# A three-stage network, expert layer: coefficients made row by row, V's gathers 2 rows behind U's, rings of five and eleven

## The chip, the cores and the metric

The kernel runs on one core of one Trainium2 chip. The metric is the device time of one execution in microseconds, the median of several. A second figure, the span, is the time from the first to the last recorded instruction of the one execution that the hardware profiler took.

## What is computed

The network has two layers over 640 tokens of width 1024 (128 of a prompt, 512 of a sample). Each layer mixes the tokens (a matrix memory, a gated delta rule, an attention) and then applies a product-key retrieval over 16,384 one-neuron experts. The change touches the second part alone:

```
def _peer(h, wq, keys, u, v):
    ...
        q = (xi @ wq).reshape(P_TOKBLOCK, P_HEADS, 2, P_DQ // 2)
        s = jnp.einsum('nhcd,hckd->nhck', q, keys).astype(F32)
        sv, si = lax.top_k(s, P_TOPK)
        ...
        fv, fi = lax.top_k(cand, P_TOPK)
        eidx = jnp.take_along_axis(cidx, fi, -1)
        gw = jax.nn.softmax(fv, -1)
        ue = jnp.take(u, eidx, axis=0)
        ve = jnp.take(v, eidx, axis=0)
        act = jax.nn.gelu(jnp.einsum('nd,nhkd->nhk', xi, ue).astype(F32), approximate=False)
        return jnp.einsum('nhk,nhkd->nd', gw * act, ve.astype(F32))
```

For every token and each of 8 heads, 16 experts are chosen; the token's dot product with each expert's row of U goes through a gelu, is weighted by a softmax share, and scales the expert's row of V. The sum over 128 experts is the token's result.

## The kernel before, in words

The expert stage (`stage_experts`, L1872 on) runs once in each of the two layers. Tokens lie on the 128 partitions, in NT = 5 tiles. A group `i` is one tile and one head, so there are NG = 40 groups; a group has 16 rows `s`, one for each chosen expert. A row `n = 16 i + s` (640 in a layer) is: a gather of 128 rows of U, 4 KB each and 512 KB together (L1937, into `ub`), a dot product on VectorE (L1998, into `x_dots`), a gather of the 128 rows of V (L1937, into `vb`), a diagonal matrix of the row's coefficients made on ScalarE from the identity (L2121, into `x_diags`), and a product of that diagonal with the V rows on TensorE, added up in two PSUM banks over the tile's 128 rows (L2201; it shows as four matmul records a row).

The order of the work is written out by hand, one program for each engine:

- GpSimd issues all gathers in one queue. U of row n and V of row n - 24 alternate (LAG = 24). `ub` and `vb` have 6 buffers each (RING): U of row n waits for the dot product of row n - 6, V of row n for the product of row n - 6.
- VectorE does the 16 dot products of group i (`dot_row`) and between them, in pieces, the routing of group i + 2 (`route`, L1950 to L1993: top 16 of the scores, of their sums, and the expert numbers). After row 2 of group i it makes the coefficients of group i - 1 (`coefs`). `norm(t)`, two operations of 128 x 1024 (L2032, L2035), makes the input of tile t; tile 0's stands before the loop, those of tiles 1 to 4 after row 15 of groups 0 to 3. `close(t)`, four operations (L2014, L2015), adds a finished tile to the residual; it stands at row 8 of group 10, 18, 26 and 34, and after the last product.
- ScalarE waits for the coefficients of group i, makes its 16 diagonals (up to 10 ahead, DRING), then runs the gelu of group i + 1 over 16 columns at once (L2078), the exponentials of group i + 2 (L2074) and an evacuation of a query (L2084).
- TensorE has, for each row, one sixteenth of the query product of group i + 5 (L2167; QAHEAD = 5), then the row's product (L2201); the scores of a later group at row 3 (L2178) and the transposes of a tile's input at row 6 of groups 1 to 4 (L2142).

```
for n in range(PTOP * NG + LAG):
    if n < PTOP * NG:
        gather(n, table_u, ub, u_in, x_dot)
    if n >= LAG:
        gather(n - LAG, table_v, vb, v_in, x_vmm)
```

Ahead of the loops SyncE loads keys, query weights and the scale and shift rows of the norm (L1913 to L1920); `norm_scale` lies in two buffers of `vb`, `norm_shift` in one of `vb`, `gt` and `x_shift`.

## Time and profile before

| what | us |
|---|---|
| median of 3 runs | 6194.45 (6184.83 to 6211.83) |
| the profiled execution | 6189.54 |
| its span | 6187.9 |
| TensorE busy | 5143.1 (83%) |
| VectorE busy | 3376.1 (55%) |
| GpSimd busy | 3261.6 (53%) |
| ScalarE busy | 1400.2 (23%) |

The expert stage's gathers run from 1372 to 3079 us and from 4455 to 6163 us of the span, a little over half of it. The shares of the whole span therefore mix this stage with others in which GpSimd does little; they have to be read by stretches of time. In the listings PE is TensorE's matmuls, PEld its weight loads, DVE VectorE, ACT ScalarE, POOL GpSimd; L1937 is a line of the kernel, and a square bracket at the end of a row is the idle time of the engine just before, with what ended it.

### The profile page before, as it was taken

The page shows a single profiled execution, that of the slowest core. Times are in us where ns is not written, and L with a number is a line of the kernel's source. Part 1 is how long each engine was busy: PE and PEld are TensorE (multiplying, and loading weights), DVE is VectorE, ACT ScalarE, POOL GpSimd, SP SyncE. Part 2 cuts the span into 40 slices and gives each one's busy share as a digit, 9 for nine tenths or more (in the row PEclk, how much of TensorE's full clock was granted, in tenths as well). Part 3 has the DMA queues.
Part 4 walks back from the last instruction along what each step waited for, and adds up shares of the span by engine and source line. Part 5 has one row for each costly group of instructions (what it writes and reads, how often), then busy time and mean ns, then how long its engine had stood idle before and what let it go on. Part 6 is the DMA issues. An engine that isn't in the chain of part 4 may idle for free. (4 is left out here: it accounts for less than half of the span.)

```text
span 6187.9 us, 68929 instructions
## 1 busy us (share of the span) xinstructions
PE 5143.1 (83%) x24692; PEld 3509.2 (57%) x24692; DVE 3376.1 (55%) x7407; ACT 1400.2 (23%) x3148; POOL 3261.6 (53%) x3126
## 2 busy tenths in 40 slices
PE   6978898986888888887769788989768888887887
PEld 5767888973444444443357678889734444443432
DVE  3355552137666666666333655521476666666663
ACT  2132232121222212222122312421112222212221
POOL 2223420227777777777621234202277777777775
PEclk8888998998999999999978889989899999999999
DMA  4310012239999999999933100122499999999998
GB/s 144 123 44 8 1 42 65 77 128 341 409 405 404 401 405 407 402 404 383 354 134 117 44 8 1 42 65 79 137 361 409 407 406 400 403 407 372 407 404 345
DMA packets 505582, 1530.52 MB, mean 247 GB/s; under 512 B 56674, under 2 KB 153650, under 8 KB 502932
## 3 DMA queue, kind: packets, MB, share of 16 engines
q0 software_dynamic: 370112, 1343.53, 55.4%
q1 hardware_dynamic: 132468, 180.39, 8.8%
q8 instruction: 202, 3.31, 0.2%
q10 hardware_dynamic: 2656, 2.11, 0.1%
q14 instruction: 144, 1.18, 0.1%
HBM read 1520.75 MB, written 5.09 MB: 247 GB/s over the span
## 5 line engine op out<-in xcount | busy, mean ns | idle before, releaser
L2201 PE MATMUL pb<-vb,x_diags 128*128 128x512 f32 x5120 | 2494.2, 611 | 633.5 <-DMA vb<-in_p_v,x_idx 617.4
L1998 DVE CUSTOM_DVE_ANT_0 ub<-ub,h 128x1024 f32<-128x1024 f32 x1280 | 1567.6, 1225 | 1073.6 <-DMA ub<-in_p_u,x_idx 1063.2
L2201 PEld LDWEIGHTS pb<-vb,x_diags 128*128 128x128 f32 x5120 | 872.8, 189 | 1533.6 <-issue 1304.5
L1937 POOL DMA_INDIRECT ub<-in_p_u,x_idx x1280 | 1293.3, 1010 | 486.4 <-issue 362.5
L1937 POOL DMA_INDIRECT vb<-in_p_v,x_idx x1280 | 1288.0, 1006 | 412.0 <-issue 261.5
L2167 PEld LDWEIGHTS pb<-h2T,Wq 128*128 128x128 f32 x2560 | 459.7, 192 | 501.6 <-issue 499.6
L2121 ACT ACTIVATE x_diags<-identity,x_coefs 128x128 f32<-128x128 f32 x1280 | 415.8, 392 | 546.5 <-PE pb L2201 491.1
L2167 PE MATMUL pb<-h2T,Wq 128*128 128x128 f32 x2560 | 471.4, 276 | 1.4 <-ACT h2T L2095 1.4
L244 PE MATMUL pb<-e_Whi,hS_hi 128*128 128x256 f32 x1280 | 381.7, 298 | 38.3 <-DVE e_Wlo L1819 38.3
L245 PE MATMUL pb<-e_Wlo,hS_hi 128*128 128x256 f32 x1280 | 359.8, 281 | 0.0
L246 PE MATMUL pb<-e_Whi,hS_lo 128*128 128x256 f32 x1280 | 359.4, 281 | 0.0
L2084 ACT ACTIVATE x_qT<-pb 128x256 f32<-128x256 f32 x80 | 30.6, 383 | 1335.9 <-PE pb L2167 1335.9
L1828 DVE TENSOR_TENSOR e_sg<-e_sg,pb 128x256 f32<-128x256 f32 x120 | 50.5, 421 | 442.2 <-PE pb L1769 442.2
L1524 POOL TENSOR_TENSOR g_AM<-g_AtW,con 128x512 f32<-128x512 f32 x120 | 177.9, 1500 | 184.5 <-PE pb L1577 135.8
L244 PEld LDWEIGHTS pb<-e_Whi,hS_hi 128*128 128x128 f32 x1280 | 242.5, 189 | 42.1 <-DVE e_Wlo L1819 39.1
L245 PEld LDWEIGHTS pb<-e_Wlo,hS_hi 128*128 128x128 f32 x1280 | 242.6, 190 | 3.1
L246 PEld LDWEIGHTS pb<-e_Whi,hS_lo 128*128 128x128 f32 x1280 | 241.5, 189 | 0.0
L1857 POOL TENSOR_TENSOR mg<-mg,e_sg 128x256 f32<-128x256 f32 x80 | 87.7, 1097 | 273.1 <-DVE e_sg L1828 273.1
L1854 POOL COPY mg<-e_sg 128x256 f32<-128x256 f32 x40 | 32.7, 817 | 366.1 <-DVE e_sg L1828 366.1
L1587 PE MATMUL pb<-g_Tt,g_EX 128*128 128x128 f32 x960 | 176.9, 278 | 0.0
L1577 PE MATMUL pb<-g_Tv,g_AM 128*128 128x128 f32 x960 | 145.0, 303 | 33.9 <-POOL g_AM L1524 33.9
L2090 ACT ACTIVATE x_sc<-pb 128x256 f32<-128x256 f32 x80 | 30.7, 383 | 609.4 <-PE pb L2178 607.6
(407 smaller groups left out, 8086.8 us busy)
## 6 DMA issues: line engine op xcount, KB each, us to landing
adaW<-in_ada_w SPq DMA_DIRECT2D x40, 1024.0 KB, 10.7
e_Wg<-in_w_in SPq DMA_DIRECT2D x24, 1024.0 KB, 6.1
ub<-in_p_u,x_idx POOLq DMA_INDIRECT x1280, 7.2
vb<-in_p_v,x_idx POOLq DMA_INDIRECT x1280, 7.2
m_W<-in_w_in SPq DMA_DIRECT2D x16, 1024.0 KB, 5.8
Wq<-in_p_wq SPq DMA_DIRECT2D x8, 2048.0 KB, 17.0
g_W<-in_w_in SPq DMA_DIRECT2D x10, 1024.0 KB, 5.4
yT<-in_ada_w SPq DMA_DIRECT2D x8, 1024.0 KB, 5.5
```

Source lines behind the costliest of these rows:

```text
L244: mm(out, lhs(0, k), rhs(0, k), start=(k == 0), stop=False)
L245: mm(out, lhs(0, k), rhs(1, k), start=False, stop=False)
L246: last = mm(out, lhs(1, k), rhs(0, k), start=False, stop=(k == n_k - 1))
L1524: G.tensor_tensor(v4(AM[d][:, :]), v4(AtW[d][:, :]), lvlT(d, j), ALU.mult).then_inc(g_atm, 1)
L1577: last = mm(B[1][:, sl(h)], AM[d][:, sl(h)], Tv[d][:, sl(h)], start=True, stop=True)
L1587: last = mm(B[3][:, sl(h)], EX[d][:, sl(h)], Tt[d][:, sl(h)], start=True, stop=True)
L1857: G.tensor_tensor(dst, dst, sg[:, i % 4, :], ALU.add).then_inc(e_ad, 1)
L1937: G.indirect_dma_start(ring[:, n % RING, :], None, table, bass.IndirectOffsetOnAxis(ap=idx[:, i % LIVE, s:s + 1], axis=0)).then_inc(in_[n ...
L1998: V.tensor_tensor_reduce(out=ub[:, n % RING, :], in0=ub[:, n % RING, :], in1=h2[:, t, :], scale=1.0, scalar=0.0, op0=ALU.mult, op1=ALU.add ...
L2121: S.activation(diag[:, n % DRING, :], ident[:, :], ACT.Copy, scale=coef[:, i % LIVE, s:s + 1]).then_inc(x_diag, 1)
L2167: last = mm(pb[4 + i % 2][:, c * P:(c + 1) * P], Wq[:, k, (2 * h + c) * P:(2 * h + c + 1) * P], hT[:, k, t * P:(t + 1) * P], start=(k == 0 ...
L2201: last = mm(pb[2 * (t % 2) + j][:, :], diag[:, n % DRING, :], vb[:, n % RING, 512 * j:512 * j + 512], start=(h == 0 and s == 0), stop=(h = ...
```

## The change

- V's gathers run 2 rows behind U's in place of 24. U has 5 buffers, V has 11. A diagonal has 4 buffers in place of 10.
- ScalarE makes each row's coefficient by itself (`coef_row`): gelu of one column, multiplication by the share, diagonal. VectorE's `coefs` is replaced by `shares`, which divides a group's exponentials by their sum, for group i + 1 at row 2 of group i. The exponentials of a group are taken at row 12 on ScalarE.
- The norms of tiles 1 to 3 stand ahead of the first dot product, that of tile 4 behind it. Their scale and shift rows for the sample lie in V's last two buffers, and V's gather 9 waits for the fifth norm. The load of `gt` no longer waits for the norms.
- Transposed inputs are kept for two tiles in place of five; the transposes of tile t + 1 stand in group 8t + 3 and use the PSUM banks of the next tile's sum. Queries are made 4 groups ahead in place of 5. `close(t)` stands at row 8 of group 8(t + 1).

The diff without the lines that name semaphores:

```diff
...
-RING = 6
-DRING = 10
+URING, RING = 5, 11
+DRING = 4
...
-AHEAD, QAHEAD = 2, 5
-LAG = 24
+AHEAD, QAHEAD = 2, 4
+TURN_AT = PH - QAHEAD - 1
+LAG = 2
...
 def stage_experts(l, h2, Wq, kT, vb):
...
-    u_in = [sem(f"u_in{i}") for i in range(RING)]
+    u_in = [sem(f"u_in{i}") for i in range(URING)]
...
-        ub = sb(st, "ub", [P, RING, DM])
+        ub = sb(st, "ub", [P, URING, DM])
...
-        shift = sb(st, "x_shift", [P, DM])
...
-        norm_scale, norm_shift = (vb[:, 2, :], gt[:, :]), (vb[:, 3, :], shift[:, :])
+        norm_scale, norm_shift = (vb[:, 2, :], vb[:, RING - 2, :]), (vb[:, 3, :], vb[:, RING - 1, :])
...
             @block.sync
             def _(sp):
...
-                sp.wait_ge(n_h, NT)
...
             @block.gpsimd
             def _(pool):
-                def gather(n, table, ring, in_, used):
+                def gather_u(n):
...
+                    if n >= URING:
+                        pool.wait_ge(x_dot, n - URING + 1)
+                    G.indirect_dma_start(ub[:, n % URING, :], None, table_u,
+                                         bass.IndirectOffsetOnAxis(ap=idx[:, i % LIVE, s:s + 1], axis=0)).then_inc(u_in[n % URING], 16)
...
+                def gather_v(n):
+                    i, s = n // PTOP, n % PTOP
...
-                        pool.wait_ge(used, n - RING + 1)
-                    elif n == 0 and table is table_v:
+                        pool.wait_ge(x_vmm, n - RING + 1)
+                    elif n == 0:
...
-                    G.indirect_dma_start(ring[:, n % RING, :], None, table,
-                                         bass.IndirectOffsetOnAxis(ap=idx[:, i % LIVE, s:s + 1], axis=0)).then_inc(in_[n % RING], 16)
+                    elif n == RING - 2:
+                        pool.wait_ge(n_h, NT)
+                    G.indirect_dma_start(vb[:, n % RING, :], None, table_v,
+                                         bass.IndirectOffsetOnAxis(ap=idx[:, i % LIVE, s:s + 1], axis=0)).then_inc(v_in[n % RING], 16)
...
-                        gather(n, table_u, ub, u_in, x_dot)
+                        gather_u(n)
...
-                        gather(n - LAG, table_v, vb, v_in, x_vmm)
+                        gather_v(n - LAG)
...
             @block.vector
             def _(dve):
...
                 def dot_row(i, s):
...
-                    dve.wait_ge(u_in[n % RING], 16 * (n // RING + 1))
-                    V.tensor_tensor_reduce(out=ub[:, n % RING, :], in0=ub[:, n % RING, :], in1=h2[:, t, :], scale=1.0, scalar=0.0,
+                    dve.wait_ge(u_in[n % URING], 16 * (n // URING + 1))
+                    V.tensor_tensor_reduce(out=ub[:, n % URING, :], in0=ub[:, n % URING, :], in1=h2[:, t, :], scale=1.0, scalar=0.0,
...
-                def coefs(i):
+                def shares(i):
...
-                    dve.wait_ge(x_gelu, i + 1)
-                    V.scalar_tensor_tensor(out=coef[:, b, :], in0=dot[:, b, :], scalar=nm[:, b, 2:3], in1=fv[:, b, :],
-                                           op0=ALU.mult, op1=ALU.mult).then_inc(x_coef, 1)
+                    V.tensor_scalar(fv[:, b, :], fv[:, b, :], nm[:, b, 2:3], None, ALU.mult).then_inc(x_w, 1)
...
                 def close(t):
...
+                rstd(1, NT)
...
+                norm(1)
...
-                dve.wait_ge(n_h, 1)
...
-                rstd(1, NT)
+                norm(2)
+                norm(3)
                 for i in range(NG):
...
                     if i == 0:
...
+                        dve.wait_ge(n_h, NT - 1)
                     for s in range(PTOP):
+                        if s == 0 and i % PH == 0:
+                            dve.wait_ge(n_h, i // PH + 1)
...
                         if i == 0:
...
+                            if s == 0:
+                                shares(0)
+                                norm(NT - 1)
+                            if s == 10:
+                                shares(1)
...
-                        if s == 15 and 0 <= i < NT - 1:
-                            norm(i + 1)
-                            dve.wait_ge(n_h, i + 2)
-                        if s == 2 and i >= 1:
-                            coefs(i - 1)
-                        if s == 8 and i >= PH + 2 and i % PH == 2:
+                        if s == 2 and 1 <= i < NG - 1:
+                            shares(i + 1)
+                        if s == 8 and i >= PH and i % PH == 0:
...
-                coefs(NG - 1)
...
-                def gelu(i):
-                    act.wait_ge(x_dot, PTOP * (i + 1))
-                    S.activation(dot[:, i % LIVE, :], dot[:, i % LIVE, :], ACT.Gelu).then_inc(x_gelu, 1)
+                def coef_row(i, s):
+                    b, n = i % LIVE, PTOP * i + s
+                    act.wait_ge(x_dot, n + 1)
+                    S.activation(dot[:, b, s:s + 1], dot[:, b, s:s + 1], ACT.Gelu).then_inc(x_gelu, 1)
+                    act.wait_ge(x_gelu, n + 1)
+                    if s == 0:
+                        act.wait_ge(x_w, i + 1)
+                    S.activation(coef[:, b, s:s + 1], dot[:, b, s:s + 1], ACT.Copy, scale=fv[:, b, s:s + 1]).then_inc(x_coef, 1)
+                    act.wait_ge(x_coef, n + 1)
+                    if n >= DRING:
+                        act.wait_ge(x_vmm, n - DRING + 1)
+                    S.activation(diag[:, n % DRING, :], ident[:, :], ACT.Copy, scale=coef[:, b, s:s + 1]).then_inc(x_diag, 1)
...
                 def q_evac(i):
...
                 def norm_evac(t):
...
-                        S.activation(hT[:, 4 * j:4 * j + 4, t * P:(t + 1) * P], v4(pb[2 + j][:, :] if t else pb[4 + j][:, :]), ACT.Copy).then_inc(n_ev, 1)
+                        S.activation(hT[:, t % 2, 4 * j:4 * j + 4, :], v4(pb[2 * (t % 2) + j][:, :] if t else pb[4 + j][:, :]), ACT.Copy).then_inc(n_ev, 1)
...
-                    if first == 0:
-                        norm_evac(0)
-                        for i in range(2):
-                            q_evac(i)
-                            sc_evac(i)
-                for i in range(2, QAHEAD):
+                norm_evac(0)
+                for i in range(QAHEAD):
...
-                for i in range(AHEAD):
-                    weights(i)
-                gelu(0)
+                    if i == 0:
+                        weights(0)
                 for i in range(NG):
-                    act.wait_ge(x_coef, i + 1)
                     for s in range(PTOP):
-                        n = PTOP * i + s
-                        if n >= DRING:
-                            act.wait_ge(x_vmm, n - DRING + 1)
-                        S.activation(diag[:, n % DRING, :], ident[:, :], ACT.Copy, scale=coef[:, i % LIVE, s:s + 1]).then_inc(x_diag, 1)
+                        coef_row(i, s)
...
-                        if s == 10 and 0 <= i - 1 < NT - 1:
-                            norm_evac(i)
-                    if i + 1 < NG:
-                        gelu(i + 1)
-                    if i + AHEAD < NG:
-                        weights(i + AHEAD)
+                        if s == 7 and i == 0:
+                            weights(1)
+                        if s == 10 and i % PH == TURN_AT and i // PH < NT - 1:
+                            norm_evac(i // PH + 1)
+                        if s == 12 and i + AHEAD < NG:
+                            weights(i + AHEAD)
...
             def _(pe):
                 def norm_transposes(t):
...
+                    if t >= 2:
+                        pe.wait_ge(x_add, 2 * (t - 1))
...
-                        bank = pb[2 + j] if t else pb[4 + j]
-                        if t >= 2:
-                            pe.wait_ge(n_ev, 2 * t)
+                        bank = pb[2 * (t % 2) + j] if t else pb[4 + j]
...
-                        last = mm(pb[4 + i % 2][:, c * P:(c + 1) * P], Wq[:, k, (2 * h + c) * P:(2 * h + c + 1) * P], hT[:, k, t * P:(t + 1) * P],
+                        last = mm(pb[4 + i % 2][:, c * P:(c + 1) * P], Wq[:, k, (2 * h + c) * P:(2 * h + c + 1) * P], hT[:, t % 2, k, :],
...
                 for i in range(NG):
...
-                    if h == 0 and t == 1:
-                        pe.wait_ge(n_ev, 2 * NT)
-                    if h == 0 and t >= 2:
-                        pe.wait_ge(x_add, 2 * (t - 1))
+                    if h == 0 and t >= 1:
+                        pe.wait_ge(n_ev, 2 * t + 2)
                     for s in range(PTOP):
...
-                        if s == 6 and 0 <= i - 1 < NT - 1:
-                            norm_transposes(i)
+                        if s == 6 and h == TURN_AT and t < NT - 1:
+                            norm_transposes(t + 1)
...
 def stage_peer(l):
...
-        hT = sb(st, "h2T", [P, KD, TOK])
+        hT = sb(st, "h2T", [P, 2, KD, P])
...
```

## Rows read from the trace of the kernel before

**Rows 1.** The page: the whole span in 40 slices.

```profile
POOL 2223420227777777777621234202277777777775
DMA  4310012239999999999933100122499999999998
```

**Rows 2.** Windows: six stretches of layer 0's expert stage, one of layer 1's.

```profile
core 0: us, PE busy (x) PEld busy (x) DVE busy (x) ACT busy (x) POOL busy (x), PEclk, DMA share, GB/s
1372.20:1423.90 51.70, 11.13 (x78) 10.56 (x78) 45.35 (x126) 7.99 (x22) 29.39 (x26) 0.61 0.78 255
1423.90:1491.20 67.30, 49.19 (x133) 24.16 (x134) 48.28 (x116) 9.13 (x26) 53.25 (x47) 0.92 0.96 360
1491.20:2825.10 1333.90, 1128.76 (x3233) 558.66 (x3232) 903.53 (x2228) 287.27 (x748) 1021.95 (x1024) 1.00 1.02 404
2825.10:2915.10 90.00, 68.83 (x189) 32.51 (x188) 55.48 (x138) 17.77 (x46) 70.47 (x65) 1.00 0.98 367
2915.10:3035.40 120.30, 90.22 (x186) 31.25 (x185) 65.38 (x133) 26.93 (x61) 91.71 (x94) 1.00 1.02 408
3035.40:3087.90 52.50, 50.07 (x115) 21.14 (x113) 5.30 (x11) 9.13 (x21) 24.71 (x26) 1.00 0.81 293
...
5574.50:5709.40 134.90, 104.75 (x299) 51.61 (x297) 83.16 (x206) 26.29 (x69) 105.65 (x96) 1.00 0.98 368
```

**Rows 3.** Waits of GpSimd, 1500 to 3030: us in total, times, longest.

```profile
POOL ub L1937 <- issue: 169.7, 557, 0.3
POOL vb L1937 <- issue: 89.3, 293, 0.3
POOL vb L1937 <- PE pb L2201: 89.3, 293, 0.3
```

**Rows 4.** Order of time, VectorE and GpSimd at 2853.

```profile
2853.46 1.23 DVE L1998 CUSTOM_DVE_ANT_0 ub<-ub,h 128x1024 f32<-128x1024 f32 x1 [1.70 <-DMA ub<-in_p_u,x_idx]
2856.37 1.23 DVE L1998 CUSTOM_DVE_ANT_0 ub<-ub,h 128x1024 f32<-128x1024 f32 x1 [0.81 <-DMA ub<-in_p_u,x_idx]
...
2853.72 1.78 POOL L1937 DMA_INDIRECT vb<-in_p_v,x_idx  x1 [0.30 <-issue]
2855.81 0.94 POOL L1937 DMA_INDIRECT ub<-in_p_u,x_idx  x1 [0.30 <-issue]
2857.06 1.36 POOL L1937 DMA_INDIRECT vb<-in_p_v,x_idx  x1 [0.30 <-issue]
```

**Rows 5.** Order of time at the stage's end: GpSimd, VectorE, TensorE.

```profile
3035.45 0.94 POOL L1937 DMA_INDIRECT ub<-in_p_u,x_idx  x1 [0.30 <-issue]
3036.70 1.01 POOL L1937 DMA_INDIRECT vb<-in_p_v,x_idx  x1 [0.31 <-PE pb L2201]
...
3043.34 1.22 DVE L1998 CUSTOM_DVE_ANT_0 ub<-ub,h 128x1024 f32<-128x1024 f32 x1 [1.33 <-DMA ub<-in_p_u,x_idx]
...
3087.92 0.69 DVE L2014 TENSOR_TENSOR x_y<-pb,x_gt 128x512 f32<-128x512 f32 x1 [42.70 <-PE pb L2201]
...
3044.73 43.16 PE L2201 MATMUL pb<-vb,x_diags 128*128 128x512 f32 x100 [0.60 <-DMA vb<-in_p_v,x_idx]
```

**Rows 6.** Order of time at the stage's beginning, VectorE.

```profile
1362.70 0.29 DVE L1959 MAX8 x_sv<-x_sc 128x8 f32<-128x128 f32 x1 [7.21 <-ACT x_sc L2090]
...
1377.35 1.25 DVE L1998 CUSTOM_DVE_ANT_0 ub<-ub,h 128x1024 f32<-128x1024 f32 x1 [4.88 <-DMA ub<-in_p_u,x_idx]
...
1414.06 1.28 DVE L2032 SCALAR_TENSOR_TENSOR h<-x,nrm_ss,x_gt 128x1024 f32<-128x1024 f32 x1
1415.38 1.23 DVE L2035 TENSOR_TENSOR h<-h,x_shift 128x1024 f32<-128x1024 f32 x1
```

**Rows 7.** Order of time on ScalarE, 2328 to 2331.

```profile
2327.70 0.40 ACT L2121 ACTIVATE x_diags<-identity,x_coefs 128x128 f32<-128x128 f32 x1 [2.15 <-PE pb L2201]
2328.12 1.28 ACT L2078 ACT_TABLE_LOAD   x1
2330.69 0.21 ACT L2078 ACTIVATE x_dots<-x_dots 128x16 f32<-128x16 f32 x1 [1.28 <-DVE x_dots L1998]
```

More of the change, by code:

```diff
@@ L1876, in stage_experts @@
                 "keys_in", "nrm_in_prompt", "nrm_in_sample", "nrm_sq", "nrm_ms", "nrm_root", "nrm_rstd", "nrm_mul", "nrm_h", "nrm_tr", "nrm_ev", "next_base")]
-            u_in = [sem(f"u_in{i}") for i in range(RING)]
+            u_in = [sem(f"u_in{i}") for i in range(URING)]
             v_in = [sem(f"v_in{i}") for i in range(RING)]
-            (x_kt, x_ke, x_q, x_qe, x_s, x_se, x_gt, x_iota, x_idx, x_nm, x_ex, x_dot, x_gelu, x_coef, x_diag, x_vmm, x_add, x_rd) = [sem("x_" + n) for n in (
-                "keys_transposed", "keys_evac", "q", "q_evac", "scores", "scores_evac", "gt_in", "iota_in", "indices", "neg_max", "exp", "dot", "gelu", "coef", "diag", "v_product", "x_updated", "scores_read")]
+            (x_kt, x_ke, x_q, x_qe, x_s, x_se, x_gt, x_iota, x_idx, x_nm, x_ex, x_w, x_dot, x_gelu, x_coef, x_diag, x_vmm, x_add, x_rd) = [sem("x_" + n) for n in (
+                "keys_transposed", "keys_evac", "q", "q_evac", "scores", "scores_evac", "gt_in", "iota_in", "indices", "neg_max", "exp", "weights", "dot", "gelu", "coef", "diag", "v_product", "x_updated", "scores_read")]
             table_u = A["p_u"].rearrange("l e d -> (l e) d")
```

## The prediction, made before the run

> **What bounds the kernel now.** I began with the page's 40 slices: outside the expert stage GpSimd and the DMA engines do little, inside it both stay high from one end to the other [rows 1]. So I cut one expert stage, layer 0's, into windows that begin and end at gathers of U: row 0 is issued at 1372.2, row 48 at 1491.2, row 639 (the last) at 3035.4, and the closing additions begin at 3087.9 [rows 2]. That makes three parts: 119.0 us for the first 48 rows, 1544.2 for the next 591 (2.613 us a row), 52.5 for the tail; together 1715.7. Layer 1 goes the same way.
>
> In the middle part, TensorE runs at the full of its two clocks and is busy 85% of the time, the DMA engines show a share of 1.02, and GpSimd is idle only in steps of 0.3 us [rows 2, 3]: 1024 gathers took 1021.95 us and 1024 such steps make 307, together nearly all of the 1333.9. GpSimd never waits for a buffer there. A gather takes 0.94 us, except where VectorE is in an operation with two inputs when it starts. The dot product from 2853.46 to 2854.69 made the gather of 2853.72 last 1.78, until just after its end; the one from 2856.37 stretched the gather of 2857.06 to 1.36; the gather of 2855.81, with no dot product under way, took 0.94 [rows 4]. So the bound is the gather stream, GpSimd and DMA together: 2 x (0.94 + 0.30) = 2.48 us a row without stretching, 408 GB/s or 2.57 in the best window, 2.81 in a bad one (90.0 us for 32 rows) [rows 2].
>
> The two ends are where other things bound. During the first 25 rows only U moves: VectorE is busy 45.35 of 51.7 us while the DMA engines carry 255 GB/s [rows 2]. In the tail the last U row is issued at 3035.45, its dot product starts 7.9 us later, and only then can the last group's coefficients exist; TensorE then works through 25 rows without a pause, 43.16 us, 1.73 a row [rows 5]. These 25 products come late because V is 24 rows behind.
>
> **The change, part by part.**
>
> The tail. After the last U row three V rows remain (637, 638, 639), 1.25 us apart. The first is issued 1.25 after it [rows 5] and lands 7.9 later like the U row, at 9.2 after the last U issue; TensorE needs three rows of 1.73, and the end is at 14.4. Row 639's own chain is shorter: dot product ended at 9.1, about 1 us on ScalarE, ready at 10.1, V landed at 11.7. With something for the hand-overs I take 15, against 52.5: a gain of 37.5 a layer. The closing additions stay.
>
> The head. The 24 gathers of V taken out of the tail now stand among the first rows. Two U rows go alone (2.5 us), then 46 pairs lead to row 48. Their rate is the main unknown, since the trace has no pairs on a fresh start. Bounds: 2.56, nearly the best window, and 3.15, a guess from two gathers of 1.24 each stretched by about 0.33, which is what a start at a random moment costs when two-input operations fill 60% of VectorE. The nearest row is the window right behind, 1423.9 to 1491.2, where VectorE catches up: 67.3 us for 23.5 pairs, 2.86; next the bad window at 2.81 [rows 2]. I take 2.8: 2.5 + 46 x 2.8 = 131.3. The norms of tiles 2 and 3 (2.5 us each [rows 6]) now run while the first U row is in flight; VectorE was idle for 4.88 us there, so they cost VectorE nothing, but they stretch the first gathers: 2 us, between 0 and 4. Head 133.3 against 119.0: a loss of 14.3.
>
> The norm of tile 1 falls into VectorE's 7.21 us of waiting for the first scores [rows 6]. If its shift row landed late, up to 2.5 us would show; I take none. The norm of tile 4 holds the second dot product by 2.5 us, but the norm behind row 15 is gone, and the queue has gathers to run. What is behind them on GpSimd is covered by the rate above.
>
> The middle, 591 rows: same gathers in the same alternation, same dot products, same routing. `shares` has two small operations as `coefs` had. The four inner closes only move by two groups. I leave 1544.2. Two covers have to hold. First U's five buffers: the dot product of a row ends 7.9 + 1.23 = 9.1 us after its issue [rows 5], and the gather five rows on comes at 5 x 2.61 = 13.1, a margin of 3.9 where six buffers gave 6.6. A close (4 x 0.69 = 2.8 us) fits. Second ScalarE: a column's gelu and its multiplication at no more than 0.21 and 0.40, and a diagonal at 0.40 are 1.0 us a row of 2.6, plus two table loads of 1.28 per group, as before [rows 7]. V of a row is issued 2 x 2.6 + 1.3 = 6.5 after U of it and lands at 14.4; the diagonal is ready at 10.1, or behind two table loads and the exponentials (estimated at half a us) by 13.2. When ScalarE waits at a group's end for TensorE's last slice of a query product (it stands behind the product of row 14, which ends near 16.3 after that row's U), it is free at about 17.1, and the next diagonal is ready at 18.1, with V landing at 19.6. If any of this is late, eleven V buffers let TensorE lag up to 8 more rows before GpSimd notices. The transposes of the later tiles (8 small matmuls) move under the same cover, and `gt`'s earlier load, 512 KB or 1.3 us, only changes place. All at nothing.
>
> The sum: 37.5 - 14.3 = 23.2 us a layer, 46 for two. The profiled execution took 6189.5 (span 6187.9), so it would take 6143; the median of the runs is 4.9 higher, so I say 6148.
>
> **A rule against a row.** By the rows, a dot product in progress holds a gather back to its end [rows 4]. The Trainium skill, page "SBUF — State Buffer", section "Who interferes with whom", says that a two-input VectorE operation contends with GpSimd's reads of SBUF, and infers that descriptor generation is left alone because it needs the write interface. By that inference the new head would run unstretched, which is the first rival. The row shows the opposite for these gathers, which read their indices from SBUF.
>
> **The rivals.**
>
> A: the head is nearly free. With V in between, U arrives slower, VectorE has pauses and gathers fall into them; pairs go at 2.56. Head 2.5 + 117.8 = 120.3, loss 1.3, net 36.2 a layer: 6189.5 + 4.9 - 72 = 6122. If the bad windows (90.0 and 134.9 us [rows 2], 32 and 48 rows, some 17 us over the usual rate together) also vanish, 6105. For it: layer 0's last 47 rows took 120.3 us, 2.56 a row [rows 2]. Against: VectorE has two routings to do in group 0.
>
> B: the head eats most of it. Pairs at 3.15 until row 48: 147.4 + 2, loss 30.4, net 7 a layer: 6180, no measurable change. For it: gathers stretch each other into lateness when VectorE is full. Against: at 3.15 us a row VectorE would be half idle.
>
> C, slower: U's ring of five locks the stream into the bad state. When a close or a routing peak delays a dot product beyond the 3.9 us margin, GpSimd waits, the DMA queue empties, each dot product then falls on the V gather two places on, as at 2853, and the rate stays at 2.81. All 591 rows of both layers at 2.81 cost 1182 x 0.2 = 236 us more: 6384. It outweighs the gain and reaches half a per cent slower from an average of 2.613 + (46 + 31)/1182 = 2.68. For it: bad windows exist. Against: GpSimd shows no wait for a dot product in the middle, and 2.8 fits into 3.9.
>
> D: it does not do what it says, because gelu of single columns needs a table load each: 1.28 + 1.0 = 2.3 us a row still fits; two loads a row would be 3.6 and cost 1280 us. Against: diagonals follow both gelu and exponentials without a load.
>
> **How the numbers follow.** The forecast 0.52, A 0.23, B 0.15, C 0.08, D 0.02. 31 us, half a per cent, is about what a measurement can tell from none; "faster" needs 6163 or less. The forecast lies there nearly always, A always, B hardly: faster 0.75, same 0.16, slower 0.09. The range takes A with its best middle, 6105, and B with a margin, 6185.
>
> **What would show it.** Right: the tail from the last U to the closing additions at 15 us; V's first gather some 4 us after U's first; row 48 at 125 to 137 us; 591 rows in 1530 to 1560; no wait of GpSimd for dot products in the middle. Wrong: a middle above 2.68 a row, GpSimd waiting for `x_dots` or for products, TensorE waiting for diagonals in every row, or more than 78 table loads a layer.

## The result and the profile after

The changed kernel takes 6172.33 us, the median of 20 runs (6148.74 to 6195.26); the kernel before took 6188.01 in 20 runs beside it (6173.98 to 6215.21). The ratio is 0.9971 with a 95% interval of 0.9959 to 0.9982: some 18 us faster, which is under half a per cent. I had forecast 46. The profiled execution took 6175.07 us (span 6173.4).

I cut both layers of the changed kernel as [rows 2] cut layer 0 before: row 0 to row 48, then to the last gather of U (row 639), then to the closing additions. Columns as in [rows 2].

```profile
1368.80:1502.50 133.70, 105.14 (x335) 55.42 (x335) 96.42 (x246) 55.65 (x160) 105.05 (x95) 0.97 0.99 370
1502.50:3078.10 1575.60, 1292.20 (x3599) 622.35 (x3598) 1020.34 (x2495) 657.29 (x1993) 1215.29 (x1183) 1.00 1.01 394
3078.10:3090.70 12.60, 10.24 (x23) 3.67 (x21) 3.84 (x8) 2.71 (x9) 3.83 (x4) 1.00 0.66 264
4450.70:4580.70 130.00, 104.79 (x333) 55.19 (x332) 96.39 (x246) 54.40 (x158) 100.00 (x95) 0.97 0.99 379
4580.70:6143.70 1563.00, 1288.83 (x3596) 620.94 (x3596) 1020.33 (x2496) 657.53 (x1992) 1202.68 (x1183) 1.00 1.01 397
...
6143.70:6157.20 13.50, 11.26 (x24) 4.23 (x24) 4.00 (x10) 3.61 (x12) 3.87 (x4) 1.00 0.66 264
```

The same windows over layer 1 of the kernel before, which [rows 2] did not cut:

```profile
4455.10:4575.10 120.00, 59.79 (x211) 34.56 (x212) 93.48 (x241) 17.07 (x46) 80.80 (x73) 0.79 0.88 314
4575.10:6119.50 1544.40, 1288.48 (x3606) 622.67 (x3605) 1024.60 (x2499) 332.21 (x855) 1184.29 (x1183) 1.00 1.02 402
6119.50:6172.00 52.50, 49.93 (x115) 21.04 (x113) 5.41 (x12) 9.12 (x21) 24.65 (x26) 1.00 0.81 294
```

| us | head, layer 0 / 1 | middle, 591 rows | tail |
|---|---|---|---|
| before | 119.0 / 120.0 | 1544.2 / 1544.4 | 52.5 / 52.5 |
| forecast | 133.3 | 1544.2 | 15 |
| after | 133.7 / 130.0 | 1575.6 / 1563.0 | 12.6 / 13.5 |

Head and tail came close to what was worked out: together they brought 54 us where the forecast had 46. The miss is the middle: 31.4 and 18.6 us more for the same 591 rows, 50 in all. So the three parts of both layers are only 4 us shorter than before, while the span of this pair of executions shrank by 14.5; the other 10 us lie ahead of each layer's first gather. They are not credited to the change: the first gather of layer 0 stands at 1372.2 before and 1368.8 after, and in the other traces of this study anywhere from 1358 to 1375. The middle, too, differs from trace to trace. In u6v10 and after_stt below, two kernels as fast as the changed one, the two middles take 3116 and 3121 us together; here they take 3139, and 3089 before.

The column that grew with the middle is GpSimd's: 1215.29 us of gathers against 1184.13 before [rows 2], 31.2 more for the same number; in layer 1 1202.68 against 1184.29, 18.4 more. TensorE and VectorE did the same work in it as before. So the middle's added time is, to within 0.3 us a layer, the time that gathers take longer.

GpSimd's waits in that part answer to [rows 3]; columns: total us, times, longest.

```profile
POOL ub L1933 <- issue: 178.9, 587, 0.3
POOL vb L1945 <- issue: 128.6, 422, 0.3
POOL vb L1945 <- PE pb L2211: 51.8, 170, 0.3
POOL ub L1933 <- DVE x_idx L2001: 1.2, 4, 0.3
```

Again only steps of 0.3 us. No gather waits for a dot product or a buffer, so the shorter ring holds nothing up. ScalarE's cover held too. These are its costliest groups from 1502 to 3025, nearly the whole of that part, with busy us, mean ns of one, and idle time before them:

```profile
L2099 ACT ACTIVATE x_diags<-identity,x_coefs 128x128 f32<-128x128 f32 x572 | 230.5, 403 | 18.5
L2095 ACT ACTIVATE x_coefs<-x_dots,x_fv 128x1 f32<-128x1 f32 x572 | 169.7, 297 | 18.7
L2091 ACT ACTIVATE x_dots<-x_dots 128x1 f32<-128x1 f32 x572 | 115.7, 202 | 700.3 <-DVE x_dots L2006 699.0
L2091 ACT ACT_TABLE_LOAD x36 | 46.2, 1283 | 0.6
L2086 ACT ACT_TABLE_LOAD x35 | 44.9, 1283 | 0.6
```

A row costs 0.20 + 0.30 + 0.40 = 0.90 us of ScalarE, with still two table loads a group, and ScalarE idles 699 us waiting for dot products. Gelu, scaled copy and diagonal alternate without a load between them.

**Where the lost time is.** From the issue of each U gather and the start of its dot product I took two numbers for every group of 16 rows: us per row, and the latency L from issue to dot product. Where VectorE waits for its data, I read L as a measure of how much work the DMA queue holds; no view shows the queue itself. L stays for many groups near one of a few values, about 6.7, 7.9 and 9.2 us, steps of roughly 1.28, the pace of one gather, and a row then takes 2.56 to 2.62 us. With L near 6 a row takes about 2.8 (2.65 to 2.9). Half of all gathers start under a dot product in either state, but in the first most of them start near its end: a gather takes 0.98 us on average in groups below 2.60 a row, and 1.09 in groups above 2.70. Two windows in layer 0 of the changed kernel, the first at the pace of 2.56 to 2.62, the second over groups 33 to 38:

```profile
2205.20:2309.00 103.80, 89.59 (x260) 44.34 (x259) 69.06 (x168) 47.52 (x140) 79.12 (x82) 1.00 1.03 409
2767.50:3037.00 269.50, 200.98 (x501) 86.71 (x502) 157.60 (x379) 103.60 (x318) 210.92 (x192) 0.99 0.99 372
```

Groups above 2.70 a row from group 3 on: before 4 and 5 in the two layers, after 11 and 9. Most of them hold a close or follow one: group 24, with a close in it, then 25; groups 33 to 38 after the close in group 32. Group 4, slow in both layers of the changed kernel, has no close near it, and the close in group 8 is followed by no slow group. Here is GpSimd in order of time at the close of group 24 of the changed kernel (start, duration, operation, idle before):

```profile
2408.22 1.92 POOL L1933 DMA_INDIRECT ub<-in_p_u,x_idx  x1 [0.30 <-issue]
2410.44 0.94 POOL L1945 DMA_INDIRECT vb<-in_p_v,x_idx  x1 [0.30 <-issue]
...
2419.31 0.95 POOL L1933 DMA_INDIRECT ub<-in_p_u,x_idx  x1 [0.30 <-issue]
2420.57 1.40 POOL L1945 DMA_INDIRECT vb<-in_p_v,x_idx  x1 [0.30 <-issue]
2422.28 1.57 POOL L1933 DMA_INDIRECT ub<-in_p_u,x_idx  x1 [0.30 <-issue]
2424.15 1.56 POOL L1945 DMA_INDIRECT vb<-in_p_v,x_idx  x1 [0.30 <-PE pb L2211]
2426.01 1.91 POOL L1933 DMA_INDIRECT ub<-in_p_u,x_idx  x1 [0.30 <-issue]
```

And VectorE beside it:

```profile
2417.49 0.69 DVE L2021 TENSOR_TENSOR x<-x,x_y 128x512 f32<-128x512 f32 x1
2418.22 1.22 DVE L2006 CUSTOM_DVE_ANT_0 ub<-ub,h 128x1024 f32<-128x1024 f32 x1
...
2425.89 1.22 DVE L2006 CUSTOM_DVE_ANT_0 ub<-ub,h 128x1024 f32<-128x1024 f32 x1
2428.28 1.23 DVE L2006 CUSTOM_DVE_ANT_0 ub<-ub,h 128x1024 f32<-128x1024 f32 x1 [1.16 <-DMA ub<-in_p_u,x_idx]
2432.71 1.23 DVE L2006 CUSTOM_DVE_ANT_0 ub<-ub,h 128x1024 f32<-128x1024 f32 x1 [3.20 <-DMA ub<-in_p_u,x_idx]
```

Row 393 (U issued at 2408.22) starts its dot product at 2418.22, behind the four additions, and row 399 (issued at 2426.01) at 2432.71: L falls from 10.0 to 6.7 in six rows. VectorE catches up without pauses, its operations lie on one gather after the other (1.40, 1.57, 1.56, 1.91 in place of 0.94), each U row is issued later than it would have been, and VectorE then waits 3.20 us for data.

How long a gather is stretched depends on how much of the dot product is left when it starts. In the changed kernel 1276 gathers start under a dot product. Those that find 0.1 to 0.3 us of it left take 1.01 us on average, those that find 0.9 or more take 1.83, and the longest of all 2.00; gathers that start under none take 0.95.

### The profile page after: what moved, and what is told of

The parts are those of the page before. It is cut to its first block and busy times, and to the rows that moved or that the text cites. A ratio compares the mean times of both kernels' runs of the same rounds, so it can differ in the third digit from the quotient of the medians.

```text
span 6173.4 us, 72543 instructions
## 1 busy us (share of the span) xinstructions
PE 5145.8 (83%) x24692; PEld 3501.6 (57%) x24692; DVE 3377.2 (55%) x7407; ACT 2119.3 (34%) x5632; POOL 3312.2 (54%) x3126
## 5 line engine op out<-in xcount | busy, mean ns | idle before, releaser
L1945 POOL DMA_INDIRECT vb<-in_p_v,x_idx x1280 | 1325.2, 1035 | 390.2 <-issue 296.6
L2091 ACT ACTIVATE x_dots<-x_dots 128x1 f32<-128x1 f32 x1280 | 258.9, 202 | 1589.1 <-DVE x_dots L2006 1586.0
L2099 ACT ACTIVATE x_diags<-identity,x_coefs 128x128 f32<-128x128 f32 x1280 | 515.9, 403 | 41.5
L2095 ACT ACTIVATE x_coefs<-x_dots,x_fv 128x1 f32<-128x1 f32 x1280 | 379.6, 297 | 41.8
L1807 ACT ACTIVATE e_sg<-pb 128x256 f32<-128x256 f32 x120 | 46.3, 386 | 455.3 <-PE pb L246 455.3
```

The costliest lines, as they stand in the source:

```text
L1945: G.indirect_dma_start(vb[:, n % RING, :], None, table_v, bass.IndirectOffsetOnAxis(ap=idx[:, i % LIVE, s:s + 1], axis=0)).then_inc(v_in[n ...
L2091: S.activation(dot[:, b, s:s + 1], dot[:, b, s:s + 1], ACT.Gelu).then_inc(x_gelu, 1)
L2095: S.activation(coef[:, b, s:s + 1], dot[:, b, s:s + 1], ACT.Copy, scale=fv[:, b, s:s + 1]).then_inc(x_coef, 1)
L2099: S.activation(diag[:, n % DRING, :], ident[:, :], ACT.Copy, scale=coef[:, b, s:s + 1]).then_inc(x_diag, 1)
```

## The experiments

Eighteen kernels were run. Ratios are to the kernel before on the same chip, whose medians were 6185.8 to 6198.0 us; the intervals are 95%. A ratio can differ from the quotient of the two medians by about 0.1%; where that matters, both are given.

| run | base and edit | us | ratio |
|---|---|---|---|
| lag24 | after, V 24 rows behind again | 6224.35 | 1.0050 [1.0033, 1.0068] |
| u6v10 | after, U 6 and V 10 buffers | 6170.67 | 0.9968 [0.9947, 0.9989] |
| u5_before | before, U 5 buffers | 6190.57 | 1.0003 [0.9988, 1.0017] |
| psum | after, dot product's second input in PSUM | 6100.91 | 0.9847 [0.9826, 0.9868] |
| coefrow | before, coefficients row by row | 6224.15 | 1.0063 [1.0041, 1.0086] |
| pad | before, 3 junk copies a row | 6184.86 | 0.9999 [0.9981, 1.0017] |
| padchain | before, 2 chained junk copies a row | 6188.33 | 1.0001 [0.9983, 1.0019] |
| padgelu | before, junk gelu and scaled copy a row | 6187.51 | 0.9988 [0.9970, 1.0006] |
| psum_before | before, second input in PSUM | 6147.65 | 0.9945 [0.9924, 0.9967] |
| psum_coefrow | coefrow, second input in PSUM | 6149.93 | 0.9933 [0.9908, 0.9958] |
| psum_u6 | psum, U 6 and V 10 | 6092.00 | 0.9840 [0.9817, 0.9863] |
| shares_dve | before, one VectorE operation more | 6212.58 | 1.0047 [1.0026, 1.0068] |
| shares_stt | the same in another form | 6212.74 | 1.0040 [1.0018, 1.0061] |
| after_act | after, one VectorE operation less | 6106.04 | 0.9870 [0.9845, 0.9896] |
| after_stt | after, that operation in another form | 6174.86 | 0.9974 [0.9956, 0.9992] |
| after_late | after, `shares` behind row 13 | 6135.19 | 0.9913 [0.9887, 0.9939] |
| coefrow_act | coefrow, one VectorE operation less | 6197.47 | 1.0016 [1.0001, 1.0031] |
| psum_act | psum_u6, one VectorE operation less | 6084.25 | 0.9829 [0.9812, 0.9847] |

**Which part of the change costs.** lag24 undoes the lag (and with it the queries' lead and the place of `shares` and of the closes):

```diff
-        AHEAD, QAHEAD = 2, 4
+        AHEAD, QAHEAD = 2, 5
-        LAG = 2
+        LAG = 24
```

> The changed kernel with V's gathers again 24 rows behind U's (queries 5 groups ahead, the shares of group i - 1 at row 2 of group i, the closes at row 8 of groups 10, 18, 26, 34, as before); rings of five and eleven, coefficients row by row and the early norms stay. Theory depth (V close behind U leaves the gather queue shallow at the head, so each close throws the stream into the slow phase): the 591 middle rows come back to about 1545 us a layer with landings of 7.9 us or more, head 119 and tail 52: no difference from the kernel before (ratio 1.000). Theories ring (U's five buffers) and ScalarE (its longer program and its three operations a row): the middle stays at 1560 to 1575, head and tail as before, ratio 1.006 to 1.009.

It takes 6224, so the lag's step (with what was undone beside it) is worth some 52 us and everything else in the change costs some 34. The ratio, 1.0050, lies nearest to the second forecast, and so does the trace: middles of 1569.5 and 1556.4 us. With V 24 rows behind again the middle stays long, so the short lag is not what lengthened it. u6v10 and u5_before move one buffer (`URING, RING = 6, 10`; `ub` with 5 in the kernel before):

> The changed kernel with six buffers for U and ten for V. Theory ring: the middle comes back to 1545 us a layer, ratio 0.988 to 0.990. Theories depth and ScalarE: as the changed kernel, ratio 0.997, middle 1560 to 1575.

> The kernel before with five buffers for U in place of six, nothing else. Theory ring: middle 15 to 30 us a layer longer, ratio 1.005 to 1.010. Theories depth and ScalarE: ratio 1.000, middle about 1545, though less room for a deep queue may cost a little.

Neither moves the time: rival C's ring of five is out. coefrow puts the row by row coefficients alone into the kernel before:

```diff
-                            V.scalar_tensor_tensor(out=coef[:, b, :], in0=dot[:, b, :], scalar=nm[:, b, 2:3], in1=fv[:, b, :], ...
+                            V.tensor_scalar(fv[:, b, :], fv[:, b, :], nm[:, b, 2:3], None, ALU.mult).then_inc(x_w, 1)
...
+                                coef_row(i, s)
```

> The kernel before with ScalarE's part alone: gelu and coefficient row by row, VectorE divides the exponentials by their sum at the old place; LAG 24, rings of six, norms and closes as before. Theory ScalarE (its row-by-row program is what makes the middle longer): ratio 1.003 to 1.007, the 591 middle rows 1555 to 1575 us a layer, instruction packets of the small queue 172 in place of 144. If it is something else that the variant with V 24 rows behind shared with the changed kernel (early norms, eleven V buffers, four diagonals): 1.000, middle about 1545.

6224: this part alone costs 0.63%, about 39 us, and 39 less 52 is nearly the change's result. The kept trace is of the fastest of its six executions, 6198, and its middles of 1549.1 and 1552.7 us show only 13 of the 39. The cost therefore rests on the median and the ratio, and that all of it lies in the middle is not shown.

**Is it the stretched gathers?** psum copies the tile's input into two PSUM banks once a tile, and the dot product reads it there (the scores then share the banks of the queries):

```diff
-... in0=ub[:, n % URING, :], in1=h2[:, t, :], ...
+... in0=ub[:, n % URING, :], in1=hp[:, :], ...
```

> The changed kernel with the dot product's second input in PSUM (the tile's row copied there once a tile; scores share the banks of the queries). If a dot product with two SBUF inputs is what stretches gathers, no gather is stretched by it any more: all gathers near 0.94 us, rows at the DMA's own 2.56 us in head and middle alike, head 120, middle 1513, tail 15, near 6040 us in all, ratio 0.976, and no slow phase. If the stretching has another cause: as the changed kernel, 0.997. If the dot product gets slower with an input from PSUM: over 1.23 us, harmless up to 1.5.

> The kernel before with the dot product's second input in PSUM. Without stretched gathers the middle should be 1531 us a layer as in the changed kernel with PSUM, head about 117, tail 52: 1700 against 1716 a layer, ratio 0.995. Then the change itself, between two kernels without stretching, is worth about 29 us a layer (tail 52 to 18, head 117 to 122), 58 in all, near what was predicted; in the original pair it gave 18.

> coefrow (the kernel before with gelu and coefficient row by row) with the dot product's second input in PSUM. If row-by-row coefficients cost only because they shift dot products against gathers that these can stretch: no difference from psum_before, ratio 0.994 to 0.995. If they cost by themselves: psum_before's 0.9945 plus the 0.0063 of coefrow, 1.001.

> The changed kernel with PSUM and with six buffers for U, ten for V. In the PSUM kernel a U gather waits for the dot product five rows back, and the groups with a close take 2.74 us a row. With six buffers these should fall to about 2.6: 2 us a close, up to 16 us in all, ratio 0.982. If the DMA alone sets the rate there, no difference: 0.985.

GpSimd's gathers from 1600 to 2900 us, first in the changed kernel, then in psum; columns: count, busy us, mean ns, idle before.

```profile
L1933 POOL DMA_INDIRECT ub<-in_p_u,x_idx x492 | 505.1, 1027 | 150.0 <-issue 148.8 <-DVE x_idx L2001 1.2
L1945 POOL DMA_INDIRECT vb<-in_p_v,x_idx x492 | 495.3, 1007 | 150.0 <-issue 118.0 <-PE pb L2211 32.0
```

```profile
L1935 POOL DMA_INDIRECT ub<-in_p_u,x_idx x501 | 480.1, 958 | 193.4 <-DVE x_dots L2008 103.5 <-issue 89.9
L1947 POOL DMA_INDIRECT vb<-in_p_v,x_idx x501 | 474.7, 947 | 152.9 <-issue 139.8 <-PE pb L2216 13.1
```

With the second input in PSUM a gather takes 947 to 958 ns, nearly the 0.94 of an undisturbed one. It takes 0.95 also when it starts under a dot product, whatever is left of it, where the changed kernel's take 1.11 on average. The dot product stays as long as it was, 1.22 us. GpSimd is now so far ahead that it waits 103.5 us for dot products to free a buffer. psum_u6 gives them one buffer more and its middles are no shorter (1530.4 and 1529.3 against 1531.0 and 1531.5), so this wait costs nothing measurable.

The middle of layer 0 in psum_before, then in psum, columns as in [rows 2]:

```profile
1470.30:2999.60 1529.30, 1285.90 (x3600) 621.61 (x3599) 1027.95 (x2500) 331.10 (x853) 1128.21 (x1182) 1.00 1.02 406
```

```profile
1492.60:3023.60 1531.00, 1286.53 (x3595) 620.39 (x3593) 1023.82 (x2500) 655.19 (x1990) 1125.55 (x1182) 1.00 1.02 406
```

Without stretching the parts behave as forecast. Row by row coefficients cost nothing measurable (psum_coefrow 6150 against psum_before 6148). From psum_before to psum the tail goes from 56.5 to 18 us a layer and the head from 110 and 111 to 122 and 123, a gain of 53 us in all, and the middles cost 4. The whole change brings 47 us by the medians (6148 to 6101) and 61 by the ratios; I had forecast 46 for the original pair and, before this run, 58 for this one. So what was missing goes with the stretching, and the working of the two ends was sound.

One expectation missed by 60 us. psum was to take 6040 with a middle of 1513, rows at 2.56; it took 6101, with 1531 or 2.59 a row. Its groups alternate between 2.50 and 2.62 us a row, and those with a close take 2.74, with six buffers for U as with five. No run says what holds them there.

**Is it ScalarE?** Three runs put junk work on ScalarE in every row of the kernel before; padgelu has the shape of `coef_row`:

```diff
+                                S.activation(junk[:, 2 * s:2 * s + 1], ident[:, 0:1], ACT.Gelu).then_inc(x_j, 1)
+                                act.wait_ge(x_j, 2 * n + 1)
+                                S.activation(junk[:, 2 * s + 1:2 * s + 2], junk[:, 2 * s:2 * s + 1], ACT.Copy, scale=ident[:, 1:2]).then_inc(x_j, 1)
```

> The kernel before with three more copies of one column on ScalarE after every diagonal, which nobody waits for: the number of ScalarE instructions of the changed kernel (48 a group) without its chain of waits. If the number of instructions (their fetching, with some 28 more small instruction packets on the DMA engines) is what costs: ratio and middle as with coefrow, 1.003 to 1.007. If it is the row-by-row chain: 1.000.

> The kernel before with two one-column copies ahead of every diagonal on ScalarE, each with a semaphore that ScalarE itself waits for: the changed kernel's chain of three operations and its semaphore traffic, but on a scratch column and not on the dot products. If the chain itself (waits, increments, later diagonals) costs: ratio 1.004 to 1.008 as coefrow's 1.0063. If what costs is the reading and writing of the dot products or VectorE's part: 1.000.

> The kernel before with a junk gelu of one column and a junk scaled copy of it, each waited for, ahead of every diagonal: padchain (1.0001) with its first copy turned into the gelu that coefrow has there. Its outputs are unchanged. If ScalarE's row by row pattern with a gelu in it is what cost coefrow 38 us at an unchanged number of VectorE operations: 6210 to 6235, ratio 1.004 to 1.008. If ScalarE's work off the stream's path is innocent in this form too: 6180 to 6197, ratio 0.999 to 1.001; then coefrow's loss stays open between the order of waits and VectorE's operation.

All three: no change. Neither more instructions to fetch, nor a longer chain, nor the gelu costs more than 0.2%, by the intervals. None of the junk waits for a dot product, though, as `coef_row` does.

**Is it a VectorE operation?** shares_dve adds one operation of 128 x 16 behind row 2 of every group of the kernel before (three where there were two), and the product behind it becomes a plain one; shares_stt writes the added operation in another form.

```diff
+                            link(V.tensor_scalar(fv[:, b, :], fv[:, b, :], nm[:, b, 2:3], None, ALU.mult))
```

> The kernel before with VectorE's part alone: the exponentials are scaled by one over their sum in an operation of their own (128x16, as in shares), and the coefficients are the product of the two, one small operation more a group; gelu and diagonals as before. If this operation, or the moment at which it stands, is what costs: 1.004 to 1.008. If ScalarE's row-by-row part does: 1.000.

> The kernel before with the shares scaled on VectorE in the form scalar_tensor_tensor; shares_dve did it as tensor_scalar and took 6213, ratio 1.0047. If the form decides: 6185 to 6195, ratio 0.999 to 1.001. If any operation more at that place does it: 6205 to 6220, 1.003 to 1.006.

6213 both times: 80 operations of 0.23 us, some 19 us of work on an engine that idles a third of the time, cost 21 us by the medians and 25 to 29 by the ratios. The form does not matter. In the changed kernel I took that operation away (after_act: ScalarE does the scaling, 0.31 us a group), changed its form (after_stt) and moved `shares` (after_late: `s == 13` for `s == 2`).

```diff
-                            V.tensor_scalar(fv[:, b, :], fv[:, b, :], nm[:, b, 2:3], None, ALU.mult).then_inc(x_w, 1)
...
+                                S.activation(fv[:, b, :], fv[:, b, :], ACT.Copy, scale=nm[:, b, 2:3]).then_inc(x_sh, 1)
```

> The changed kernel, but the division by the sum is done by ScalarE (one scaled copy of 128 x 16 a group, some 0.3 us) and VectorE keeps the reciprocal alone, so VectorE has 40 small operations a layer fewer. Theory: VectorE's extra small operation costs about 29 us in the stretched stream, so the time falls from 6172 to 6140 to 6155, ratio 0.992 to 0.995. Rival (the operation itself is innocent, the loss belongs to coefficients made row by row in general): 6165 to 6180, ratio 0.996 to 0.999.

> The changed kernel with the same operation of 128 x 16 in the form scalar_tensor_tensor (the second operation passes its input through) in place of tensor_scalar. If the form tensor_scalar holds something that GpSimd needs: 6140 to 6155, ratio 0.992 to 0.995. If it is any operation at that place, by the time it adds ahead of the next dot products: 6165 to 6180, ratio 0.996 to 0.999.

> The changed kernel with both operations of shares behind row 13 in place of row 2 of each group, where VectorE has fewer pieces of routing. If the place decides (an operation more where VectorE is fullest): 6140 to 6160, ratio 0.992 to 0.996. If the operation costs wherever it stands: 6165 to 6180, 0.996 to 0.999.

after_act takes 6106, 66 us less than the changed kernel and far more than either theory had said; after_late finds 37 of them; after_stt none. In order of time on VectorE, row 2 of group 19 in the changed kernel:

```profile
2190.72 1.23 DVE L2006 CUSTOM_DVE_ANT_0 ub<-ub,h 128x1024 f32<-128x1024 f32 x1 [1.32 <-DMA ub<-in_p_u,x_idx]
...
2193.05 0.16 DVE L2012 RECIPROCAL x_nm<-x_nm 128x1 f32<-128x1 f32 x1
2193.25 0.23 DVE L2013 TENSOR_SCALAR x_fv<-x_fv,x_nm 128x16 f32<-128x16 f32 x1
2193.39 1.22 DVE L2006 CUSTOM_DVE_ANT_0 ub<-ub,h 128x1024 f32<-128x1024 f32 x1
```

and in after_act:

```profile
2173.67 1.23 DVE L2006 CUSTOM_DVE_ANT_0 ub<-ub,h 128x1024 f32<-128x1024 f32 x1 [1.32 <-DMA ub<-in_p_u,x_idx]
...
2176.00 0.16 DVE L2012 RECIPROCAL x_nm<-x_nm 128x1 f32<-128x1 f32 x1
2176.23 1.22 DVE L2006 CUSTOM_DVE_ANT_0 ub<-ub,h 128x1024 f32<-128x1024 f32 x1
```

Between these two dot products VectorE is full with the first piece of routing. With the operation the next dot product starts 2.67 us after the last, 0.11 behind the stream's 2.56; without it 2.56; in shares_dve it is 2.89 (medians over groups 3 to 37). This distance alone does not tell what held the dot product back. In after_late, which has neither operation of `shares` here, it is 2.67 as well, but VectorE has paused for data in between:

```profile
2224.23 1.23 DVE L2006 CUSTOM_DVE_ANT_0 ub<-ub,h 128x1024 f32<-128x1024 f32 x1 [1.32 <-DMA ub<-in_p_u,x_idx]
...
2226.91 1.22 DVE L2006 CUSTOM_DVE_ANT_0 ub<-ub,h 128x1024 f32<-128x1024 f32 x1 [0.39 <-DMA ub<-in_p_u,x_idx]
```

What separates the kernels is whether this dot product starts without a pause before it: in 94 and 89% of groups 3 to 37 of the changed kernel's two layers, in 97 and 94% in the kernel before, in 17 and 11% in after_act, in none in after_late. In after_act's middle, from group 3 on, no group is above 2.70, and the middle fell below that of the kernel before:

```profile
1497.50:3025.90 1528.40, 1285.94 (x3590) 621.19 (x3591) 1013.10 (x2457) 665.66 (x2026) 1167.95 (x1182) 1.00 1.02 406
...
4534.60:6064.20 1529.60, 1288.03 (x3597) 621.82 (x3595) 1015.35 (x2458) 666.85 (x2027) 1164.42 (x1183) 1.00 1.02 406
```

The close of group 24, layer 1, in after_act, GpSimd in order of time:

```profile
5437.35 0.94 POOL L1945 DMA_INDIRECT vb<-in_p_v,x_idx  x1 [0.30 <-PE pb L2212]
5440.30 0.94 POOL L1933 DMA_INDIRECT ub<-in_p_u,x_idx  x1 [2.01 <-DVE x_dots L2006]
5441.54 1.04 POOL L1945 DMA_INDIRECT vb<-in_p_v,x_idx  x1 [0.30 <-issue]
5442.89 1.57 POOL L1933 DMA_INDIRECT ub<-in_p_u,x_idx  x1 [0.31 <-issue]
5444.76 0.94 POOL L1945 DMA_INDIRECT vb<-in_p_v,x_idx  x1 [0.30 <-issue]
```

Here L was 10.5 us before the close and is 9.0 behind it. GpSimd even waits 2.01 us for the dot product, the very wait of rival C, so that two U gathers start 4.2 us apart; the dot products of the rows behind it still start 2.4 to 2.6 us apart. The same close in the changed kernel began from 7.0 (in layer 0 from 7.8), and groups 25 and 26 then took 2.83 and 2.85 us a row.

**Is that all of it?** Two last runs use after_act's edit in coefrow and in psum_u6.

> The kernel before with coefficients made row by row as in coefrow (6224, ratio 1.0063), but the division by the sum on ScalarE, so VectorE has one small operation a group fewer than before and two fewer than shares_dve. Theory (the stream has a small reserve that small VectorE operations use up): 6140 to 6175, ratio 0.992 to 0.9975, faster than before without any change of LAG. Rival (the operation costs only in the changed kernel): 6190 to 6225, ratio 1.000 to 1.0063.

> The version psum_u6 (dot product's second input in PSUM, six and ten buffers; 6092, ratio 0.984) with the division on ScalarE as in after_act (6106, 0.987). Theory: both take away the same loss, the stretched stream, so together they give no more than psum_u6: 6080 to 6100, ratio 0.982 to 0.986. Rival (the two gains are different and add up, 66 us and 80 us): 6020 to 6040, ratio 0.972 to 0.976.

psum_act gives 0.9829, by its interval no less and no more than psum_u6: the two gains do not add up, as they would not if both are taken from the same stretching. coefrow_act misses the theory: it finds 27 of coefrow's 39 us, but with one VectorE operation fewer than the kernel before it is not faster than it (1.0016).

## Why the prediction was wrong

- **The bound and the rates: right.** The gather stream bounds the stage, and its bad state is the one I read at 2853 [rows 4].
- **The tail: right, a little by luck.** 12.6 and 13.5 us where I said 15. The sum took the last row's L as 7.9; it had fallen to 5.8 and 6.6, and in psum, where it is 11.3, the tail takes 18.
- **The head: right.** 133.7 and 130.0 where I said 133.3; V's first gather comes 4.65 us after U's first.
- **The middle: the step that failed.** "`shares` has two small operations as `coefs` had ... I leave 1544.2." It took 1575.6 and 1563.0, outside the 1530 to 1560 that I had named as a sign of being right. The step held that the same gathers take the same time, so the term for longer gathers stood at nothing; it measured 31.4 and 18.6 us. I had costed the middle by covers, each engine's work against its pause, and all of them held. But a row of the stream has only 2.56 - 2.50 = 0.06 us of slack before the DMA queue drains (undisturbed gathers start 1.25 us apart, and 2.56 is the pace of the groups that keep their L), and 58% of the gathers that start under a dot product take more than 0.06 us longer than 0.94. The rest is read from the traces, and no run sets the queue's depth alone: depth is built up over whole tiles and spent at closes, and the changed order has little of it when a close comes. In the group ahead of each of its eight closes L averages 6.6 to 6.8 us; before it was 7.8 or more ahead of five of the eight. The changed kernel has 20 slow groups of 16 rows in place of 9.
- **What it depends on: shown.** Take the stretching away and the change gives 47 us, where 46 were forecast (psum_before to psum). Take one 0.23 us operation out of VectorE's fullest row, which the kernel before keeps, and the changed kernel is 1.3% or 81 us below it (after_act); add one to the kernel before and that loses 21 to 29.
- **What stays open.** Per group the changed kernel has no more VectorE operations than the kernel before, and its dot product behind row 2 is as late as before (2.67 us; 2.68 before). So that operation shows the reserve, but is not by itself what the change added. The kernel before was not run with one operation fewer and its coefficients still made by the group, so how much of after_act's gain any order would have is not known. Of the 39 us that coefrow costs, ScalarE's instructions, chain and gelu are excluded by the three junk runs, and the form of VectorE's operation by the two that changed only that. What is left is the new order of hand-overs between the engines. No run separates it; coefrow_act, still no faster than the kernel before with one operation fewer, points to it. The early norms, the closes two groups earlier and the four diagonals were not tested one by one either.
- **Rivals.** A's hope that the bad windows vanish came true only in after_act and the psum runs (in psum and psum_u6 the four groups with a close stay at 2.74). B failed: the head did not eat the gain. C named the right state and the wrong cause: a bad state after closes, but with rings of five and six alike, and its average of 2.655 a row stayed short of the 2.68 from which it would have decided. D failed: two table loads a group, as before.
- **The rule against the row.** The row was right: a gather that starts under the dot product takes 1.11 us on average and up to 2.00 in the changed kernel, with both inputs in SBUF, and 0.95 in psum, with one in PSUM. The Trainium skill, page "SBUF — State Buffer", section "Who interferes with whom", infers that a two-input operation leaves descriptor generation alone; for these gathers the traces disagree, and the middle of layer 0 is 1575.6 - 1531.0 = 44.6 us shorter in psum.

## What to carry to other kernels

In a gather stream that issues only a few per cent faster than the DMA engines carry, an edit to an engine that has pauses on average was not free here: look at the rows in which that engine has no pause, and count what one more operation does to the one behind it. When a forecast part comes out right and the rest is missing, cut the profile into the same parts and compare one engine's busy time: here GpSimd's 31.2 us were the whole of the middle's 31.4. Then remove the interference itself, as with the second input in PSUM; if the forecast gain appears, the working was right and the cover was wrong. The best version of this study is psum_act, 6084 us, 1.7% below the kernel before and 1.4% below the changed one.

## What was unexpected of the hardware

- **Stretching by a dot product is a matter of where its second input lies.** The operation takes 1.22 us either way; the gather that starts under it takes 0.95 us with PSUM, and 1.11 on average and up to 2.00 with SBUF.
- **The time from a gather's issue to its dot product locks on steps.** 6.7, 7.9 and 9.2 us, in kernels of both orders with both inputs in SBUF, each for many groups; near 6 us a row takes 2.65 to 2.9 us in place of 2.56.
- **80 operations of 0.23 us on an engine with idle time** cost 21 to 29 us when they are added to the kernel before. Moved to ScalarE, they give 66 us in the changed kernel, 27 in coefrow, and nothing measurable in psum_u6.
